# Five key staging tiles in the key and value stage, and the norm of a pair of attention steps taken apart

### What does this kernel compute?

```python
# shared keys and values, computed once, from the residual after the first layer
k_rows, v_rows = jnp.split(modulate(x, kv_shift, kv_scale) @ p['w_kv'], 2, axis=-1)
k_rows = rope(k_rows.reshape(B, T, DIL_HEADS, DIL_HD), positions)
...
# attention in three groups (window, dilation) = (128, 1), (512, 4), (2048, 16)
for g in range(N_GROUPS):
    o, lse = dilated_group_prompt(q[:, :, g], k_ctx, v_ctx, dil, steps)   # exp, mask, P @ V, / den
    outs.append(o)
    lses.append(lse)
w = jax.nn.softmax(jnp.stack(lses), axis=0)
o = jnp.einsum('gbth,gbthe->bthe', w, jnp.stack(outs))
return o.astype(h.dtype).reshape(B, T, DIL_HEADS * DIL_HD) @ w_out
```

### Which lines change?

The key staging tiles go from two to five, used in turn; the three new ones lie in free SBUF and reuse, with an offset, the semaphores of the first loads of x. ScalarE waits for the store of five halves ago instead of two. In the attention, for the pairs of steps from 32 on, the logarithm is issued one set later than before, the exponential two sets after the logarithm, and the product one set after that, three sets later than before; before, logarithm and exponential were back to back.

```diff
@@ -132,6 +132,7 @@
 QOFF = 2
 NSU = 32
 NCB = 4
+NKST = 5
 
 
 MOD = {}
...
@@ -315,7 +316,7 @@
     masks_b = cstb[:, 544:1312]
 
 
-    d_x = [sem("d_x%d" % i) for i in range(3)]
+    d_xks = [sem("d_xks%d" % i) for i in range(3)]
     d_cinvn = sem("d_cinvn")
     d_const = sem("d_const")
     d_ccw = sem("d_ccw")
...
@@ -529,7 +530,8 @@
     ks_f = at("ks_f", 72064, [128, KC, 16], F32)
     ks_b = at("ks_b", 72576, [128, KC, 16], BF16)
     k_s = [at("k_s%d" % i, (73408, 87744, 91840)[i], [128, 2, 512], F32) for i in range(3)]
-    k_st = [at("k_st%d" % i, 85696 + i * 1024, [128, 512], BF16) for i in range(2)]
+    k_st = [at("k_st%d" % i, 85696 + i * 1024 if i < 2 else 104256 + (i - 2) * 1024, [128, 512], BF16) for i in range(NKST)]
+    ks_sem = [(d_kscr[0], 0), (d_kscr[1], 0), (d_xks[0], 16), (d_xks[1], 16), (d_xks[2], 48)]
     cs0 = at("cs0", 129664, [128, 2, 1024], F32)
 
 
...
@@ -1134,8 +1136,8 @@
                     e.wait_ge(s, 16 * n)
                 for s, n in zip(d_vout, (9, 9, 8, 8)):
                     e.wait_ge(s, 16 * n)
-                for s in d_kscr:
-                    e.wait_ge(s, 16 * 16)
+                for i, (s, n) in enumerate(ks_sem):
+                    e.wait_ge(s, n + 16 * len(range(i, 32, NKST)))
             if (f, hi) == (3, 1):
                 act_end(e, li)
                 continue
...
@@ -2235,7 +2237,7 @@
         m, lo, o = k_half(i)
         e.wait_ge(a_kb, i + 1)
         row = (m * 256 + i % 2 * 32) * T + lo
-        e.dma_start(out=bass.AP(kscr.tensor, int(kscr.offset) + row, [[64 * T, 4], [T, 32], [1, 512]]), in_=k_st[i % 2]).then_inc(d_kscr[i % 2], 16)
+        e.dma_start(out=bass.AP(kscr.tensor, int(kscr.offset) + row, [[64 * T, 4], [T, 32], [1, 512]]), in_=k_st[i % NKST]).then_inc(ks_sem[i % NKST][0], 16)
 
     def sp_kv_vout(e, vi):
         lo, nt, hb = KV_V[vi]
...
@@ -2355,9 +2357,9 @@
     def act_kv_kb(e, i):
         m, lo, o = k_half(i)
         e.wait_ge(g_ko, o + 1)
-        if i >= 2:
-            e.wait_ge(d_kscr[i % 2], 16 * (i // 2))
-        e.activation(out=tok_order(k_st[i % 2], 512), in_=by_token(k_out[i % 4], 512), func=AF.Identity).then_inc(a_kb, 1)
+        if i >= NKST:
+            e.wait_ge(ks_sem[i % NKST][0], ks_sem[i % NKST][1] + 16 * (i // NKST))
+        e.activation(out=tok_order(k_st[i % NKST], 512), in_=by_token(k_out[i % 4], 512), func=AF.Identity).then_inc(a_kb, 1)
 
     def dve_kv(e):
         left = ln_left(2)
...
@@ -2897,8 +2899,12 @@
                         e.wait_ge(p_vv, 3 * (st - 2) + j + 1)
                     lo, hi = att_cols(st, j)
                     e.activation(out=t_P[2 * (st % 2) + j][:, lo:hi], in_=slot(sn, lo, hi), func=AF.Exp, scale=0.125).then_inc(a_p, 1)
-            if n % 3 == 1 and n >= 4:
+            if n % 3 == 1 and 4 <= n < 100:
                 act_att_n(e, (n - 4) // 3)
+            if n % 6 == 2 and n >= 104:
+                act_att_ln2(e, (n - 5) // 3)
+            elif n % 6 == 4 and n >= 106:
+                act_att_ex2(e, (n - 7) // 3)
 
     def act_att_p16(e, sn, hs, b):
         e.wait_ge(p_s, sn + 1)
...
@@ -2912,17 +2918,28 @@
 
     def act_att_n(e, st):
 
-        if st >= 32 and st % 2 == 0:
-            return
+        num, den = heads(st)
+        nf = t_nf[num]
+        e.wait_ge(p_vv, 3 * st + 3)
+        if st >= 1:
+            e.wait_ge(v_nm, st)
+        e.activation(out=nf, in_=psF[den, acc_bank(st), :], func=AF.Ln).then_inc(a_nl, 1)
+        e.wait_ge(a_nl, nl_no(st) - 1)
+        e.activation(out=nf, in_=nf, func=AF.Exp, scale=-1.0).then_inc(a_nl, 1)
+
+    def act_att_ln2(e, st):
+
         num, den = heads(st)
         b = acc_bank(st)
-        nf, dn = (t_nf[num], psF[den, b, :]) if st < 32 else (t_nf2[num], psF[den, b - 1:b + 1, :])
         e.wait_ge(p_vv, 3 * st + 3)
-        if st >= 1:
-            e.wait_ge(v_nm, st if st < 32 else st - 1)
-        e.activation(out=nf, in_=dn, func=AF.Ln).then_inc(a_nl, 1)
+        e.wait_ge(v_nm, st - 1)
+        e.activation(out=t_nf2[num], in_=psF[den, b - 1:b + 1, :], func=AF.Ln).then_inc(a_nl, 1)
+
+    def act_att_ex2(e, st):
+
+        num = heads(st)[0]
         e.wait_ge(a_nl, nl_no(st) - 1)
-        e.activation(out=nf, in_=nf, func=AF.Exp, scale=-1.0).then_inc(a_nl, 1)
+        e.activation(out=t_nf2[num], in_=t_nf2[num], func=AF.Exp, scale=-1.0).then_inc(a_nl, 1)
 
     def nl_no(st):
 
...
@@ -2932,11 +2949,13 @@
         e.wait_ge(d_wqkmsk, 32 + 16)
         for b in range(2):
             dve_att_m16(e, b, 0, b)
-        for n in range(NSET + 5):
+        for n in range(NSET + 6):
             if n < NSET:
                 dve_att_m(e, n)
-            if n % 3 == 2 and NSET + 3 > n >= 5:
+            if n % 3 == 2 and 101 > n >= 5:
                 dve_att_n(e, (n - 5) // 3)
+            elif n % 6 == 5 and n >= 107:
+                dve_att_n(e, (n - 8) // 3)
             dve_q_late(e, n)
         e.wait_ge(v_nm, NSTEP)
         for i in range(2):
```

More of the change, by code:

```diff
@@ L793, in sp_prologue @@
         e.dma_start(out=badakv_sb, in_=b_adakv).then_inc(d_const, 16)
-        e.dma_start(out=x[:, :, 0:512], in_=xin[:, :, 0:512]).then_inc(d_x[0], 16)
-        e.wait_ge(d_x[0], 16)
-        e.dma_start(out=x[:, :, 512:1024], in_=xin[:, :, 512:1024]).then_inc(d_x[1], 16)
+        e.dma_start(out=x[:, :, 0:512], in_=xin[:, :, 0:512]).then_inc(d_xks[0], 16)
+        e.wait_ge(d_xks[0], 16)
+        e.dma_start(out=x[:, :, 512:1024], in_=xin[:, :, 512:1024]).then_inc(d_xks[1], 16)
         e.wait_ge(p_upu, UP[0, 0, 2, 512] + 1)
         for i, (lo, n) in list(enumerate(TILES))[2:]:
-            e.dma_start(out=x[:, :, lo:lo + n], in_=xin[:, :, lo:lo + n]).then_inc(d_x[2], 16)
+            e.dma_start(out=x[:, :, lo:lo + n], in_=xin[:, :, lo:lo + n]).then_inc(d_xks[2], 16)
     def pool_prologue(e):
@@ L1119, in act_ffn @@
                     if k == 0 and hi == 0 and f == 0:
-                        e.wait_ge(d_x[2], 48)
+                        e.wait_ge(d_xks[2], 48)
                     elif k == 0 and hi == 1 and f == 0:
@@ L1172, in dve_ffn @@
                 if u == 2:
-                    e.wait_ge(d_x[1], 16)
+                    e.wait_ge(d_xks[1], 16)
                     for k in range(KC):
@@ L2887, in act_att @@
             act_att_p16(e, b, 0, b)
-        for n in range(NSET + 3):
+        for n in range(NSET + 5):
             if n < NSET:
```

### What does the profiler show before the change?

One profiled execution on the slowest core, in us unless ns is written; L12 is line 12 of the kernel. 1 busy time (PEld: TensorE's weight loads), 2 busy tenths in 40 slices (PEclk: granted clock), 3 DMA queues, 4 the chain that ended last, 5 costly groups with the idle time before them and its releaser, 6 DMA issues.

```text
span 3205.4 us, 55673 instructions; the slowest of 8 cores (3189.7 to 3205.4 us)
## 1 busy us (share of the span) xinstructions
PE 2876.5 (90%) x19524; PEld 1609.0 (50%) x19524; DVE 1362.4 (43%) x2469; ACT 1176.8 (37%) x1921; POOL 483.4 (15%) x654
## 2 busy tenths in 40 slices
PE   3999998899879999997779999988887787999997
PEld 1445665344434446663234456644566644444664
DVE  1124424666543234245211252367675556314426
ACT  1222322665553215124432143131477755322313
POOL 0011100011111111003311011035420012000000
PEclk9999999999979999999889999999998998999998
DMA  7677875355538777665569569563457733444661
GB/s 137 134 118 126 139 124 88 53 80 79 95 83 138 122 130 133 117 100 165 162 116 132 85 101 132 81 117 100 128 142 177 181 111 83 79 74 73 127 116 54
DMA packets 213692, 363.42 MB, mean 113 GB/s; under 512 B 78816, under 2 KB 139648, under 8 KB 213168
## 3 DMA queue, kind: packets, MB, share of 16 engines
q0 software_dynamic: 82256, 236.75, 46.8%
q1 hardware_dynamic: 126816, 120.63, 13.0%
q10 hardware_dynamic: 4352, 2.49, 0.3%
HBM read 545.44 MB, written 65.78 MB: 191 GB/s over the span
## 4 chain that ended last, share of the span: by engine, by line
PE 71%; DMA 10%; issue 6%; ACT 5%; DVE 5%; SPq 1%; POOL 1%; DVEq 0%; ACTq 0%; POOLq 0%
PE psF L956 18%; PE psF L961 18%; PE psF L988 17%; DMA kscr<-k_st 4%; PE psF L2491 3%; PE psF L1010 2%; DMA f_wup<-w_up 2%; PE psF L1583 2%; PE psF L1511 1%; DMA x<-xin 1%; DMA qscr<-q_st 1%; PE psF L2827 1%; PE psF L1402 1%; PE psF L2859 1%; PE psF L3070 1%
## 5 line engine op out<-in xcount | busy, mean ns | idle before, releaser
L956 PE MATMUL psF<-f_h,f_wup 128*128 128x512 bf16 (+2 forms) x3520 | 696.3, 340 | 24.0 <-DMA f_wup<-w_up 7.3
L961 PE MATMUL psF<-f_h,f_wup 128*128 128x512 bf16 (+2 forms) x3520 | 690.7, 339 | 15.7 <-DVE f_g L1171 15.7
L1171 DVE TENSOR_TENSOR f_g<-psF,f_sa 128x512 bf16<-128x512 f32 (+2 forms) x440 | 258.9, 589 | 907.8 <-PE psF L961 853.9
L988 PE MATMUL psF<-f_g,f_wdn 128*128 128x512 bf16 (+2 forms) x2992 | 541.2, 343 | 8.1 <-DVE f_g L1171 7.6
L1105 ACT ACTIVATE f_sa<-psF 128x512 f32<-128x512 f32 (+2 forms) x440 | 225.9, 514 | 840.2 <-PE psF L956 818.1
L961 PEld LDWEIGHTS psF<-f_h,f_wup 128*128 128x128 bf16 x3520 | 345.3, 98 | 289.6 <-issue 21.8
L956 PEld LDWEIGHTS psF<-f_h,f_wup 128*128 128x128 bf16 x3520 | 339.4, 98 | 298.8 <-issue 43.0
L988 PEld LDWEIGHTS psF<-f_g,f_wdn 128*128 128x128 bf16 x2992 | 290.9, 98 | 251.8 <-issue 11.6
L669 DVE SCALAR_TENSOR_TENSOR x<-psF,mods,x 128x512 f32<-128x512 f32 (+2 forms) x160 | 103.1, 644 | 377.9 <-PE psF L988 344.4
L645 ACT ACTIVATE f_zq<-x 128x512 f32<-128x512 f32 (+2 forms) x140 | 76.6, 547 | 445.2 <-DVE x L669 371.8
L876 POOL DMA_DIRECT2D f_wup<-w_up x176 | 93.9, 535 | 797.5 <-PE psF L961 742.8
(11 more groups left out here) (307 smaller groups left out, 3367.1 us busy)
## 6 DMA issues: line engine op xcount, KB each, us to landing
f_wup<-w_up POOLq DMA_DIRECT2D x176, 512.0 KB, 7.9
f_wdn<-w_dn POOLq DMA_DIRECT2D x64, 704.0 KB, 7.2
ada_w<-w_ada POOLq DMA_DIRECT2D x64, 512.0 KB, 5.6
qscr<-q_st SPq DMA_DIRECT2D x96, 128.0 KB
x<-xin SPq DMA_DIRECT2D x4, 2048.0 KB, 26.9
g_w<-w_in_v POOLq DMA_DIRECT2D x8, 1024.0 KB, 11.0
g_w<-w_in_r POOLq DMA_DIRECT2D x8, 1024.0 KB, 10.6
g_w<-w_outa POOLq DMA_DIRECT2D x8, 1024.0 KB, 11.0
```

The costliest lines, as they stand in the source:

```text
L956: m = e.matmul(pa, lhsT=wt[:, 0, k, :], rhs=f_h[:, k, lo - h0:lo - h0 + n], start=(k == 0), stop=(k == KC - 1))
L961: m = e.matmul(pu, lhsT=wt[:, 1, k, :], rhs=f_h[:, k, lo - h0:lo - h0 + n], start=(k == 0), stop=(k == KC - 1))
L988: m = e.matmul(Y, lhsT=f_wdn[w % 2][:, kk, :], rhs=f_g[:, kk, lo - h0:lo - h0 + n], start=(kk == 0), stop=(kk == NJ - 1))
L1171: e.tensor_tensor(out=f_g[:, j, lo - h0:lo - h0 + n], in0=bank(2 + u % 2, n), in1=f_sa[u % 2][:, 0:n], op=ALU.mult).then_inc(v_g, 1)
```

### How long did it take before?

| | us |
|---|---|
| median of three runs | 3206.03 |
| the profiled execution's own time | 3207.24 |
| its span in the trace, slowest core | 3205.4 |
| TensorE busy (share of the span) | 2876.5 (90%) |
| VectorE busy | 1362.4 (43%) |
| ScalarE busy | 1176.8 (37%) |
| GpSimd busy | 483.4 (15%) |
| chain: share of DMA kscr<-k_st | 4% |

### What did the forecast say?

The prediction took the key and value stage as bound by its stores, with SyncE's issues and TensorE's matmuls next. 3206 - 27 (that stage) - 3 (attention) = 3176 us, range 3158 to 3198.

### What happened to the run time?

The edit hardly moved the run time (-0.48%).

The median after is 3189.73 us against 3209.03 us before, eight runs each; the ratio is 0.9952, 95% interval [0.9935, 0.9969], which is 15 us less. Some executions showed one die's cores at a lower granted clock and took longer; the ratio leaves them out, the medians do not, and the profile of the last experiment is of such an execution, so that of it only the attention is read. Forecast were 30 us less, 27 of them from the key and value stage and 3 from the attention. It came out the other way round.

The account below looks back on a forecast made before the run.

Parts of the forecast that it names:

- Key staging no longer waits: Key and value stage: with five staging tiles, ScalarE's 93.1 us wait for key stores should all but go.
- 27 us saved in the key and value stage, on the path to the end: Key and value stage: 16 rounds fall from 11.6 to 9.9 us each, saving 27 us of at most 41.2.
- the way to the other side: Key and value stage: stores already at their limit, wait only moves, round stays 11.6 us, time about 3210 us.
- 3 us from the attention: Attention's second half: spreading logarithm and exponential over sets saves 0.2 us per pair, 3 us for 16 pairs.

Follow-up runs that it names:

- the last experiment: Full change with the 2 MB load of output weights issued in eight pieces of 256 KB; attention 285.2 us, fastest time of the kernel 3194.34 us.

### Why was the prediction right in its direction and wrong in its size and place?

**The main cause.** The kernel became 15 us faster (ratio 0.9952) through the attention's second half alone, where TensorE no longer waits for a block of logarithm and exponential in every pair of steps and its matmuls run more of the time at 2.4 GHz: with that part of the change by itself the attention took 288.5 us instead of 303.9 and the ratio was 0.9961 [0.9946, 0.9976]; with the five key tiles by themselves it was 1.0014 [1.0002, 1.0027].

**Key staging no longer waits: right.** The step said that the 93.1 us that ScalarE idled for key stores would all but go. They fell to 10.8 us.

**27 us saved in the key and value stage, on the path to the end: wrong.** This step put a round, a sixteenth of the stage, at 11.6 us before and 9.9 us after, from what TensorE and SyncE need, and took the end of the round for the end of the stage. Three things failed.
First, the 11.6 us came from a window of 185 us. The stage itself, from TensorE's first matmul to its last, took 174.8 us on average, 10.9 us a round.
Second, the wait moved instead of going: the four tiles of bf16 values now make GpSimd wait 85.2 us for their stores, and TensorE waits 38.5 us instead of 41.2 for the value copies of ScalarE behind it. The step had SyncE's issues at 8.4 us a round, with a little added for stores that are asked for faster. The same 133 issues grew from 123.4 to 162.5 us, that is 10.2 us a round, and left SyncE almost no pause. The round came to 10.4 us, so that TensorE finished 8.0 us sooner.
Third, the stage's end is not TensorE's. VectorE waits for all value stores before the next feed-forward block's first product. That product came 199.3 us after the stage's start before and 201.6 us after; the 8.0 us came back as 8.2 us in the next block. The forecast had named this as the way to the other side, that the wait only moves to the output tiles and to SyncE's issues; at the end of the stage that is what happened, without the loss.
That it is the store stream that ends last was shown by storing only half of the f32 keys: as many stores, 4.2 MB less of about 27 MB, and the same point came at 185.7 us, the two stages together at 653.0 instead of 667.5 us.
The bytes alone don't explain it: 26 us were worked out from 161 GB/s and 15.9 us were measured. SyncE's queue had its DMA engines busy only 41.1% of the stretch (45.6% with the full change), while SyncE itself was issuing for 147.8 of 161 us. What sets the length of an issue stays open.
Not tried: VectorE's wait stands ahead of the first of 22 blocks of products, and only the last three lie over the tiles that it guards. Moving it to the twentieth block might hide the end of the store stream; no run shows it.

**3 us from the attention: the mechanism right in part, the size wrong by five times.** The step took 0.2 us per pair of steps for spreading the logarithm and the exponential (2.1 us together on ScalarE). Measured, the attention became 15.2 us shorter. A pair took 7.35 us instead of 9.72 in the median and 8.04 instead of 9.25 in the mean; with TensorE's waits for loads taken off (below), an estimate from the means gives 9.25 less 2.1/15, that is 9.1 us, against 8.04 less 12.1/15, that is 7.2 us: 1.9 us less, nearly the whole block. The forecast counted ScalarE's work, which stays, and not the chain around it: there are two score slots, the block stood between two exponentials that free them, and a delay there passes through ScalarE, VectorE's mask and TensorE in turn. TensorE's wait for the exponentials fell from 19.3 to 3.2 us.
The forecast had no term for the clock either, and two thirds of the gain stand there. TensorE's matmuls of the attention, as many as before, were busy 233.3 us instead of 243.3; all its idle time fell by 5.2 us only. The mean granted clock rose from 0.84 to 0.93 on core 3 between 2430 and 2560 us: it stood at 1.2 GHz for 40.8 us in ten pieces before and for 17.1 us in two after. Before, TensorE had stood idle there again and again, for up to 1.4 us at a time for ScalarE and up to 0.9 us for VectorE. That the shorter waits let the clock stay up is argued from this; no run changed the one without the other.
With the logarithm and exponential left together at the new place, the attention took 295.4 us. So 8.5 of the 15.4 us that the attention's part gives by itself come from the new places of the block and the product, and 6.9 from setting the exponential two sets behind the logarithm (the split); the median of a pair (7.96 us) would give the places three quarters. TensorE's waits say the same as the stage times: for ScalarE and VectorE together 35.7 us before, 26.1 with both at the new place, 18.5 with the split. The new places took away the waits for VectorE and the split those for ScalarE. Which of the two places matters was not tried.

**Where the rest of the attention's gain went.** A new wait took about 10 us: TensorE's waits for loads grew from 2.1 to 12.1 us. The bulk is one wait of some 12 us, beside a load of 2 MB of output weights that GpSimd issues in the middle. The value load that TensorE waited for was issued without delay, in 0.6 us, but within 1.3 us of the load of weights, and took 17.2 to 20.5 us to land on all eight cores; before, it was issued 3.1 to 4.2 us ahead and landed within 8.2 us. While both were out on core 3, the load of weights took 73.6% of the DMA engines' time and SyncE's queue 24.5%. Issued 14 steps later, the load of weights took a wait along, in part through SyncE's issues being held up (9.3 us in all, attention 287.4 us). In eight pieces 6.9 us were left in short waits (attention 285.2 us). So the faster pace brought the two loads together; whether it also leaves too little time for the loads by themselves was not tried.

The same rows bear on two rules of the Trainium skill. The Trainium skill, "Perfetto Trace Analysis", section "DMA Instruction — HWDGE (DVE, Sync)", says that an issue's time in the profile runs until its descriptors are generated and the sequencer is free, and does not cover the moving of the data. The trace agrees: the issue of the value load took 0.59 us on core 3, and the load landed 19.3 us after it began. The Trainium skill, "DMA: Bandwidth & Descriptors", section "Issuing engines are not separate DMA queues", says that transfers started by different engines run on the same 16 DMA engines and interleave. The trace agrees, since that load, on SyncE's queue, took 19.3 us beside GpSimd's load and at most 8.5 us on the same core before the change.

### What carries over to other kernels?

Before a stage's wait is priced, look for what the next stage's first write waits for: if that is the last store of the stage, a shorter wait inside moves idle time and saves none until the store stream itself is shorter. Look also at which writes need that wait, and whether it stands earlier than they do. A block on an in-order engine that stands between two operations which free a double buffer can cost nearly its whole length each time, however little work it is; try its place in the order before its size. And when a stretch gets faster, check which loads now go out at the same moment as a large load that another engine issues there.

### What had not been expected of the hardware

A stream of stores with 8 issues a round, rows of 1 to 2 KB, moved about 162 to 165 GB/s in all traffic with the DMA engines of its queue busy 45% of the time. More tiles in flight did not raise it; they made the issues longer, 162.5 us in all instead of 123.4 for the same 133 issues. A 2 MB load from GpSimd's queue slowed a value load that SyncE issued within 1.3 us of it to 17.2 to 20.5 us from issue to landing, where 5.9 to 8.2 us were seen before the change, with 3 to 4 us between them. On seven of the eight cores it also held up one issue of SyncE for 11.5 to 14.7 us, the median of such issues being 0.6 us; on the eighth the longest was 5.5 us, and TensorE waited 11.4 us all the same.
